# S5 skip term D u as two diagonal products in TensorE's output banks, and the products of C with the powers on GpSimd

### Which function is being tuned?

```python
step = exp(log_step); mag = exp(lam_re * step); ang = lam_im * step
abar = mag * (cos(ang) + 1j * sin(ang))
bbar = (abar - 1) / lam * b
bu = einsum('blgh,gph->lbgp', u, bbar)         # input of the state
s[l] = abar * s[l-1] + bu[l]                   # scan over positions
y = Re(einsum('lbgp,ghp->blgh', s, c)) + d_skip * u
v = gelu(y); o5 = v * sigmoid(v @ w_glu + b_glu)
```

### What does the change do?

In the preparation, the four products of C with the powers (two per half of Cblk) go from VectorE (m1, m2) to GpSimd (m3, m4, laid over Bblk and Tz). VectorE fills the first half of Cblk ahead of its products of B, the second half after them. What writes Bblk and Tz now waits until Cblk is filled. D is split into two bf16 parts. In the loop, VectorE's update of the bank goes; ScalarE lays two diagonal 128 x 128 matrices per group (the identity times either part of D) into dsk5, which has room for one pair of groups, and TensorE adds two products with U to each output bank.

```diff
+    dsk5 = h.rearrange("p a b -> p (a b)")[:, 16384:16896].rearrange("p (a b c) -> p a b c", a=2, b=2)
+    m3 = Bblk...  ;  m4 = Tz...          # f32 [128, 16, 8, 16]
 def s5_load_pool():
         pool.memset(Cm, 0.0).then_inc(sem("pz"), 1)
+        for c in range(2):
+            if c:
+                pool.wait_ge(sem("cblk"), 2)
+            else:
+                pool.wait_ge(sem("pre"), PRE_C)
+            pool.tensor_tensor(out=m3, in0=s5_pwr(Pr, 1), in1=s5_par(cs_[:, c]), op=ALU.mult)
+            pool.tensor_tensor(out=m4, in0=s5_pwr(Pi, 1), in1=s5_par(cs_[:, 1 - c]), op=ALU.mult).then_inc(sem("cprod"), 1)
+        pool.wait_ge(sem("cblk"), 4)
         pool.memset(Tz, 0.0).then_inc(sem("pz"), 1)
 def s5_pre_act():
+        act.wait_ge(sem("cblk"), 4)
         for l in range(4):
 ...
 def s5_pre_dve():
-        step(dve.tensor_tensor(out=m1, in0=pwr(Pr, 1), in1=par(cs_[:, 0]), op=ALU.mult))
-        step(dve.tensor_tensor(out=m2, in0=pwr(Pi, 1), in1=par(cs_[:, 1]), op=ALU.mult))
 ...
-        step(dve.tensor_tensor(out=m1, in0=pwr(Pr, 1), in1=par(cs_[:, 1]), op=ALU.mult))
-        step(dve.tensor_tensor(out=m2, in0=pwr(Pi, 1), in1=par(cs_[:, 0]), op=ALU.mult))
+        dve.tensor_copy(out=dhi5, in_=s5v[:, 0:32]).then_inc(sem("d5"), 1)
 ...
+        dve.wait_ge(sem("cprod"), 1)      # Cblk[..., 0, :] from m3 + m4, then the products of B
 ...
+        dve.wait_ge(sem("cprod"), 2)      # Cblk[..., 1, :] from m3 - m4
 def s5_pe():
                     pe.matmul(Y[:, 0:272], Tz[:, g, :], U[:, g, 0:272], start=True, stop=False)
+                    pe.wait_ge(sem("dsk5"), 2 * g + 2)
+                    for e in range(2):
+                        pe.matmul(Y[:, 0:272], dsk5[:, q, e, :], U[:, g, 0:272], start=False, stop=False)
 def s5_dve():
-        for i in range(19):
+        for i in range(17):
 ...
-            k = i - 3
-            if k >= 0:
-                for q in range(2):
-                    g = 2 * k + q
-                    dve.wait_ge(sem("ys5"), g + 1)
-                    dve.scalar_tensor_tensor(out=ps[4 + g % 4][:, 0:272], in0=U[:, g, 0:272], scalar=s5v[:, g:g + 1], in1=ps[4 + g % 4][:, 0:272],
-                                             op0=ALU.mult, op1=ALU.add).then_inc(sem("yst"), 1)
 def s5_act():                             # turn i, after the wait for the scan of pair i
-                    act.wait_ge(sem("yst"), g + 1)
+                    act.wait_ge(sem("ys5"), g + 1)
                     act.activation(out=U[:, g, 0:272], in_=ps[4 + g % 4][:, 0:272], func=AF.Gelu_apprx_tanh).then_inc(sem("gelu"), 1)
+            k = i - 1
+            if 0 <= k < 16:
+                if k == 0:
+                    act.wait_ge(sem("d5"), 3)
+                for q in range(2):
+                    for e in range(2):
+                        act.activation(out=dsk5[:, q, e, :], in_=s5id, func=AF.Copy, scale=dv5[:, e, 2 * k + q:2 * k + q + 1]).then_inc(sem("dsk5"), 1)
```

More of the change, by code:

```diff
@@ L249, in build, with s5_pwr, s5_par @@
     fin, fin2, fino = [t_.rearrange("p a b -> p (a b)").rearrange("p (c i s) -> p c i s", c=2, i=16) for t_ in (wv[0], wv[1], Wv[0])]
+    dv5 = arena[:, 110592 // 2:110592 // 2 + 128].bitcast(F32).rearrange("p (a b) -> p a b", a=2)
+    dhi5 = arena[:, 110848 // 2:110848 // 2 + 32]
+    dsk5 = h.rearrange("p a b -> p (a b)")[:, 16384:16896].rearrange("p (a b c) -> p a b c", a=2, b=2)
+    m3 = Bblk.rearrange("p a b c -> p (a b c)").bitcast(F32).rearrange("p (a b c) -> p a b c", a=16, b=8)
+    m4 = Tz.rearrange("p a b -> p (a b)").bitcast(F32).rearrange("p (a b c) -> p a b c", a=16, b=8)
+    S5_SH = [128, 16, 8, 16]
+    def s5_pwr(P, l):
+        return P[:, l:l + 8, :].rearrange("p l i -> p i l")[:, :, :, None].to_broadcast(S5_SH)
+    def s5_par(ap):
+        return ap[:, :, None, :].to_broadcast(S5_SH)
     xT_v = xT.rearrange("(c p) t -> p c t", p=128)
@@ L1108, in s5_weights_pool @@
         pool.dma_start(out=wglu, in_=wglu_d.rearrange("(kc p) f -> p kc f", p=128)).then_inc(sem("w_winu"), 16)
+    PRE_C = 16
     def s5_load_pool():
@@ L1216, in s5_pre_dve @@
         step(dve.tensor_tensor(out=Pi, in0=mag, in1=sn, op=ALU.mult))
+        step(dve.tensor_scalar(out=cs_[:, 1], in0=cs_[:, 1], scalar1=-1.0, scalar2=None, op0=ALU.mult))
+        assert n == PRE_C
         lr, li = lam[:, 0, :], lam[:, 1, :]
@@ L1241, in s5_pre_dve @@
         step(dve.tensor_tensor(out=bb[:, 1], in0=s1, in1=s2, op=ALU.add))
[L1243 to L1258, removed]
         dve.wait_ge(sem("pz"), 2)
-        dve.wait_ge(sem("qb"), 2)
-        step(dve.tensor_scalar(out=cs_[:, 1], in0=cs_[:, 1], scalar1=-1.0, scalar2=None, op0=ALU.mult))
         for c in range(2):
@@ L1266, in s5_pre_dve @@
                 dve.tensor_copy(out=Cm[hs_, q::2, c, :], in_=cs_[hs_, c])
-        step(dve.tensor_tensor(out=m1, in0=pwr(Pr, 1), in1=par(cs_[:, 0]), op=ALU.mult))
-        step(dve.tensor_tensor(out=m2, in0=pwr(Pi, 1), in1=par(cs_[:, 1]), op=ALU.mult))
+        dve.tensor_copy(out=dhi5, in_=s5v[:, 0:32]).then_inc(sem("d5"), 1)
+        dve.wait_ge(sem("d5"), 1)
+        dve.tensor_copy(out=dv5[:, 0], in_=dhi5).then_inc(sem("d5"), 1)
+        dve.wait_ge(sem("d5"), 2)
+        dve.tensor_tensor(out=dv5[:, 1], in0=s5v[:, 0:32], in1=dv5[:, 0], op=ALU.subtract).then_inc(sem("d5"), 1)
@@ L1269, in s5_pre_dve @@
+        dve.wait_ge(sem("cprod"), 1)
         for q in range(2):
             hs_ = slice(64 * q, 64 * q + 64)
-            dve.tensor_tensor(out=Cblk[hs_, q::2, 0, :].rearrange("p a (b c) -> p a b c", b=8), in0=m1[hs_], in1=m2[hs_], op=ALU.add).then_inc(sem("cblk"), 1)
-        dve.wait_ge(sem("cblk"), 2)
-        step(dve.tensor_tensor(out=m1, in0=pwr(Pr, 1), in1=par(cs_[:, 1]), op=ALU.mult))
-        step(dve.tensor_tensor(out=m2, in0=pwr(Pi, 1), in1=par(cs_[:, 0]), op=ALU.mult))
+            dve.tensor_tensor(out=Cblk[hs_, q::2, 0, :].rearrange("p a (b c) -> p a b c", b=8), in0=m3[hs_], in1=m4[hs_], op=ALU.add).then_inc(sem("cblk"), 1)
@@ new lines, in s5_pre_dve @@
+        step(dve.tensor_tensor(out=m1, in0=s5_pwr(Pr, 9), in1=s5_par(bb[:, 0]), op=ALU.mult))
+        step(dve.tensor_tensor(out=m2, in0=s5_pwr(Pi, 9), in1=s5_par(bb[:, 1]), op=ALU.mult))
+        dve.tensor_tensor(out=Q[:, 0], in0=m1, in1=m2, op=ALU.subtract).then_inc(sem("qb"), 1)
+        dve.wait_ge(sem("qb"), 1)
+        step(dve.tensor_tensor(out=m1, in0=s5_pwr(Pr, 9), in1=s5_par(bb[:, 1]), op=ALU.mult))
+        step(dve.tensor_tensor(out=m2, in0=s5_pwr(Pi, 9), in1=s5_par(bb[:, 0]), op=ALU.mult))
@@ L1275, in s5_pre_dve @@
+        dve.tensor_tensor(out=Q[:, 1], in0=m1, in1=m2, op=ALU.add).then_inc(sem("qb"), 1)
+        dve.tensor_copy(out=Bm[:, 0:16, 0, :], in_=bb[:, 0]).then_inc(sem("qb"), 1)
+        dve.tensor_copy(out=Bm[:, 0:16, 1, :], in_=bb[:, 1]).then_inc(sem("qb"), 1)
+        dve.wait_ge(sem("cprod"), 2)
         for q in range(2):
             hs_ = slice(64 * q, 64 * q + 64)
-            dve.tensor_tensor(out=Cblk[hs_, q::2, 1, :].rearrange("p a (b c) -> p a b c", b=8), in0=m1[hs_], in1=m2[hs_], op=ALU.subtract).then_inc(sem("cblk"), 1)
+            dve.tensor_tensor(out=Cblk[hs_, q::2, 1, :].rearrange("p a (b c) -> p a b c", b=8), in0=m3[hs_], in1=m4[hs_], op=ALU.subtract).then_inc(sem("cblk"), 1)
```

### What does the profiler show before the change?

One profiled execution on the slowest core, in us unless ns is written; L12 is line 12 of the kernel. 1 busy time (PEld: TensorE's weight loads), 2 busy tenths in 40 slices (PEclk: granted clock), 3 DMA queues, 4 the chain that ended last, 5 costly groups with the idle time before them and its releaser, 6 DMA issues.

```text
span 2237.0 us, 33593 instructions; the slowest of 8 cores (2206.9 to 2237.0 us)
## 1 busy us (share of the span) xinstructions
PE 1781.3 (80%) x10654; PEld 835.5 (37%) x10654; DVE 1089.4 (49%) x1964; ACT 717.6 (32%) x1516; POOL 486.0 (22%) x543
## 2 busy tenths in 40 slices
PE   2999999999568676877786787752465999999997
PEld 0344444444333332333333333331222444444443
DVE  1433233246225455556665655689967233333336
ACT  3211111125255543554554456131235111111134
POOL 1000000000035533553464444502610000000000
PEclk9999999999679887988888888775577999999998
DMA  9604103000464634453453443316250604030003
GB/s 228 96 1 62 24 9 49 1 1 1 61 78 82 97 50 68 83 100 66 76 96 79 69 86 62 74 52 63 44 98 1 113 1 86 1 51 7 1 19 138
DMA packets 107068, 132.79 MB, mean 59 GB/s; under 512 B 15468, under 2 KB 88940, under 8 KB 105836
## 3 DMA queue, kind: packets, MB, share of 16 engines
q0 software_dynamic: 31104, 48.81, 13.7%
q1 hardware_dynamic: 49140, 56.86, 10.0%
q10 hardware_dynamic: 26656, 24.97, 9.4%
HBM read 151.22 MB, written 27.61 MB: 80 GB/s over the span
## 4 chain that ended last, share of the span: by engine, by line
PE 65%; DVE 12%; issue 6%; ACT 6%; DMA 5%; POOL 3%; SPq 1%; DVEq 1%; ACTq 1%; POOLq 0%
PE ps L395 14%; PE ps L371 14%; PE ps L378 14%; PE ps L685 6%; PE ps L709 4%; PE ps L694 4%; ACT arena L826 2%; DVE arena L989 2%; PE ps L303 2%; DMA x<-xT 2%; PE ps L1349 1%; POOL arena L567 1%; PE ps L774 1%; DMA arena<-a_scr 1%; DVE x L993 1%
## 5 line engine op out<-in xcount | busy, mean ns | idle before, releaser
L426 DVE TENSOR_TENSOR arena<-ps,arena 128x512 bf16<-128x512 f32 (+1 forms) x220 | 131.5, 598 | 487.1 <-PE ps L378 459.2
L371 PE MATMUL ps<-h,arena 128*128 128x512 bf16 (+1 forms) x1760 | 353.1, 344 | 11.0 <-DVEq L255 6.7
L407 ACT ACTIVATE arena<-ps 128x512 f32<-128x512 f32 (+1 forms) x220 | 114.9, 523 | 751.7 <-PE ps L371 749.7
L378 PE MATMUL ps<-h,arena 128*128 128x512 bf16 (+1 forms) x1760 | 350.3, 342 | 0.5 <-DVE arena L426 0.5
L395 PE MATMUL ps<-arena 128*128 128x512 bf16 (+1 forms) x1760 | 330.0, 342 | 6.5 <-ACT arena L285 3.6
L685 PE MATMUL ps<-h,arena 128*128 128x512 bf16 (+1 forms) x1280 | 267.5, 364 | 40.2 <-ACT arena L854 23.2
L434 DVE SCALAR_TENSOR_TENSOR x<-ps,x 128x512 f32<-128x512 f32 (+1 forms) x320 | 189.2, 598 | 143.4 <-PE ps L395 142.7
L395 PEld LDWEIGHTS ps<-arena 128*128 128x128 bf16 x1760 | 152.4, 98 | 178.8 <-issue 20.0
L371 PEld LDWEIGHTS ps<-h,arena 128*128 128x128 bf16 x1760 | 151.7, 98 | 179.8 <-issue 14.9
L378 PEld LDWEIGHTS ps<-h,arena 128*128 128x128 bf16 x1760 | 151.2, 98 | 167.5 <-issue 1.7
L709 PE MATMUL ps<-arena 128*128 128x512 bf16 (+1 forms) x480 | 124.5, 397 | 92.4 <-DVE x L993 61.1
(11 more groups left out here) (243 smaller groups left out, 2122.1 us busy)
## 6 DMA issues: line engine op xcount, KB each, us to landing
arena<-a_scr ACTq DMA_DIRECT2D x31, 768.0 KB, 11.7
arena<-ssd SPq DMA_DIRECT2D x64, 192.0 KB, 3.1
ssds<-arena SPq DMA_DIRECT2D x64, 192.0 KB, 2.4
arena<-ffn_wg POOLq DMA_DIRECT2D x12, 768.0 KB, 17.4
arena<-ffn_wu POOLq DMA_DIRECT2D x12, 768.0 KB, 20.9
arena<-ffn_wd POOLq DMA_DIRECT2D x6, 1536.0 KB, 31.2
x<-xT SPq DMA_DIRECT2D x8, 1056.0 KB, 22.7
arena<-w_ssd POOLq DMA_DIRECT2D x32, 256.0 KB, 7.5
```

Source lines behind the costliest of these rows:

```text
L371: mm = pe.matmul(pg[:, :w], wg_s[b][:, kc, fc * 128:(fc + 1) * 128], h[:, kc, t0:t0 + w], start=(kc == 0), stop=(kc == 7))
L378: mm = pe.matmul(pu[:, :w], wu_s[b][:, kc, fc * 128:(fc + 1) * 128], h[:, kc, t0:t0 + w], start=(kc == 0), stop=(kc == 7))
L407: act.activation(out=sg[n % 2][:, :w], in_=ps[n % 2][:, :w], func=AF.Silu).then_inc(sem("sgd"), 1)
L426: dve.tensor_tensor(out=actb[T % 2][:, fc, :w], in0=ps[2 + n % 2][:, :w], in1=sg[n % 2][:, :w], op=ALU.mult).then_inc(sem("prod"), 1)
```

### What were the times without the change?

| | before |
|---|---|
| median of the runs | 2242.49 us |
| the profiled execution's own time, and its span (slowest core) | 2239.12 us, 2237.0 us |
| span of the eight cores | 2206.9 to 2237.0 us |
| busy PE / DVE / ACT / POOL | 1781.3 / 1089.4 / 717.6 / 486.0 us |
| S5 preparation, chain of waits | VectorE, products of B and C with the powers 1470.22 to 1505.3 us, then tables of cosines and sines to 1543 us |
| S5 loop, chain of waits | 1543 to 1632 us; successive L1375 in its middle start at 1579.98 and 1585.32 us, 5.34 us apart |
| one GpSimd product of 128x768 f32 (L567) | 1650 ns |

### What was expected?

The prediction took a ring through ScalarE, TensorE and VectorE to bound the loop: 34 us more there, 7 less in the preparation, 1 less at the loop's end, 26 us slower; 2266 us, 1.0% slower, range 2247 to 2286 us.

### Did it help?

Run time went up by 1.4%.

The changed kernel takes 2274.84 us (median of four runs, 2270.29 to 2411.74). The ratio to the kernel before is 1.0139, 95% interval 1.0107 to 1.0171: it is slower by about 31 us, 24 to 38 us.

A forecast was written before the change was run, and what follows sets the result against it.

The forecast's parts named there:

- The ring: S5 loop: ScalarE's diagonals, TensorE's output and block input, and VectorE's next turn wait on each other; about 7.6 us a turn against 5.34.
- the longer ring: S5 loop: a turn of about 7.6 us against 5.34, charged over 15 turns, 34 us more.
- a bank update less: End of the S5 loop: one of VectorE's bank updates goes, 1 us less.
- the price of the two engines slowing each other in the preparation: Preparation: VectorE and GpSimd slow each other, 2 us taken off the 9 us gained by moving four products.
- GpSimd's own pace: Preparation: GpSimd needs about 4.4 us for one product of that size at L567's pace and has time for it.
- The way on which the time would have ended on the other side: TensorE's clock rises to full, VectorE's scan meets less contention: turn about 6 us, loop 10 us more, preparation returns it, about 2241 us.

### Why the forecast direction came, and where its sum was off

The main cause of the measured outcome, 1.4% slower, is a ring in the S5 loop: from the first demodulation to the last output product the loop takes 119.8 us instead of 87.1, 32.6 of the 37 us by which the stages got longer. ScalarE lays the diagonals of pair i-1 only after it has waited for the scan of pair i and taken two GELUs; TensorE cannot form the output of pair i-1 without them; and in its program the block input of pair i+2, with which VectorE's next turn begins, stands behind that output. A turn took 7.57 us instead of 5.34, with VectorE busy for 59% of the loop instead of 95%. With the diagonals laid ahead of the wait for the scan, and every instruction kept, the loop fell from 119.8 to 81.8 us and the kernel to 0.9998 of the kernel before.

**The ring was forecast, and its terms held.** The prediction added a turn up along the ring. It put 3.04 us from the first demodulation to the wait for the scan, 1.60 for the small copy, the two GELUs and two diagonals, 2.84 for TensorE, and 0.1 for hand-overs, 7.6 us in all. The trace after has 3.04, 1.50, 2.84 and 0.19, together 7.57 us. With the diagonals put ahead of the GELUs alone the turn fell by 0.57 us, to 7.00. The diagonals were priced at 0.29 us each by ScalarE's copies of 2 columns and GELUs of 272; four back to back took 1.27 us. The Trainium skill, page "ScalarE: Activation LUTs", section "What ACT_TABLE_LOAD costs", prices an activation with one pointer operand at about 280 ns and 0.833 ns a column, some 387 ns for 128 columns by estimate; the trace agrees, with 395 ns for one.

**Loop, end of loop included: 33 us forecast, 32 measured, and that closeness is in part luck.** The forecast charged all 15 turns from the first to the last demodulation with the longer ring, 34 us; they grew by 30.5 us, 75.8 to 106.3. The first two, 1.21 and 5.26 us after and 1.21 and 5.25 before, did not change. Behind the last demodulation the forecast took 1 us off, for a bank update less; from there to the last output product the loop grew by 2.1 us, and TensorE still waited for ScalarE's diagonals there, 1.49 and 0.99 us ahead of the diagonal products of the last two pairs. The two misses cancel. What follows the loop, to the first GLU product, is some 0.6 us shorter in the mean of the cores.

**The step that failed is the price of the two engines slowing each other in the preparation.** The prediction took 9 us off VectorE for the four products of C that went to GpSimd and gave 2 us back for that price, 7 us gained; for the 2 us it gave no working. VectorE did lose the four products, 9.6 us with their gaps, but by its rows it waited 13.6 us for GpSimd: 6.7 us in two operations of 16 columns (3.66 and 3.36 us instead of 0.17) and 6.9 us in two products (5.76 and 5.75 us instead of 2.29). With memsets in place of GpSimd's products the preparation took 92.2 us instead of 105.7, so this term measures 13.5 us, not 2. With the products of C put back on VectorE and the split of D kept, the preparation took 101.2 us against 100.5 before: the split costs 0.7 us that the sum had left out, and the move to GpSimd, meant to gain 7 us, costs 4.5. The preparation came out 5.2 us longer than before, 12 us away from the forecast. What the rows show is not a small share lost but turns taken: whichever engine came second waited until the other's operation had ended, so that even an operation of 0.17 us lost 3.5. The Trainium skill, page "SBUF — State Buffer", section "Who interferes with whom", states this as a rule: a VectorE instruction with two SBUF inputs contends with a GpSimd instruction that reads SBUF, not with one that only writes, and the ports that the two share are an exclusive lock. The trace agrees with both halves: VectorE's product took 5.76 us beside GpSimd's products and 2.29 us beside its memsets.

**GpSimd's own pace was right in kind.** The forecast put it at 4.4 us a product; it took 3.85 to 3.87 us when it kept the first turn and 5.89 when it waited for VectorE. VectorE never waited for the products to be handed over: its sums from them started without idle time.

**The sum.** The forecast was 34 - 7 - 1 = 26 us. On 2242.49 us that gives 2268.5 us, not the 2266 that it names, a slip that decides nothing. Measured are 37 us by the stages and 31 us (24 to 38) by the times, 2274.84 us. The direction came because the loop's loss outweighs the preparation whichever way that goes. The way on which the time would have ended on the other side, a full clock on TensorE and less held-up scans (10 us more in the loop against 7 and 1, which is 2244 us and not its 2241), did not come: the granted clock went from 0.50 to 0.54, and two scans took 1.74 us in the loop as before.

**What the change had to give** is seen with the diagonals laid early: VectorE lost 14.5 us of bank updates, the loop got 5.3 us shorter than before the change, and the 5.2 us of the preparation took that back. A kernel with the early diagonals and the products of C on VectorE as well was not tried; by the lengths of the two stages, 81.8 and 101.2 us, it would be some 4.6 us faster than the kernel before, an estimate that the scatter of the times would hardly show.

### What carries over to other kernels?

When work moves from the engine that sets the pace to others, follow each new wait through the in-order programs until it comes back to the engine that it started from; if the ring closes within one turn and its sum is longer than any engine's own work in a turn, that sum is the new turn, however idle every engine on it is. What has no data in common with the awaited result, here diagonals that depend on D alone, is to be issued ahead of that wait. Before VectorE's work is moved to GpSimd beside other VectorE work with two SBUF inputs, price each meeting of the two at the time that the other's operation has still to run, here about 3.4 us at each of four meetings, and not at a few per cent.

### What did the runs show of the hardware that was not expected?

A memset on GpSimd, beside which VectorE's products kept their 2.29 us, held up a copy and a cast: a copy of 128x16 f32 took 3.57 us beside the memset of Tz (3.51 us) in the changed kernel, and 0.18 us in the kernel before, where that memset ran earlier and a cast of 128x272 took 3.50 us beside it instead of 0.30. So moving this memset shifted about 3.3 us from one place on VectorE's path to another. The scans of the loop, two inputs in SBUF, took 1.74 us a pair where GpSimd's next sum began 0.3 us after the first scan and 2.10 us with the diagonals laid early, where GpSimd was at work as they began (a sum of 0.72 us from 1592.59 us, the scans from 1592.82); that this is the same taking of turns was not tested.
